# Three plain output pairs instead of two ahead of the pairs by seven products, in three feed-forwards

### Which function is being tuned?

```python
D_MODEL = 1024
D_FF_2 = ((8 * D_MODEL // 3 + 255) // 256) * 256
...
def mod_norm(x, m, i, g):
    return rms_norm_2(x, g) * (1 + m[:, 3 * i + 1, None]) + m[:, 3 * i, None]

def swiglu(h, w1, w2):
    a, b = jnp.split(h @ w1, 2, axis=-1)
    return (jax.nn.silu(a) * b) @ w2

def ffn_sublayer(x, m, i, g, w1, w2):
    return x + HALF_STEP * m[:, 3 * i + 2, None] * swiglu(mod_norm(x, m, i, g), w1, w2)
```

### What was edited?

The plain pairs become three and the pairs by seven products nineteen. The parts are 3, 4, 4, 4, 3 and 4 pairs instead of 2, 4, 4, 4, 4 and 4. The groups in which the 16 activation sums are issued change, a group of four is worked two sums at a time, and the scratch of the sums has two tiles instead of four in each half. Modulation rows go beside three pairs of each part instead of two, and one fewer beside each sweep of the part of three.

```diff
 SUMS = [(m, q) for m in (5, 6, 7, 3) for q in range(4)]
-SUMS_BY = (4, 4, 2, 2, 1, 1, 0, 1, 1)
-PLAIN = 2
+SUMS_BY = (4, 2, 2, 2, 2, 1, 1, 1, 1)
+PLAIN = 3
 HALF = 384
...
 
-    sizes = (PLAIN, 4, 4, 4, 4, 4) if crossed(j, l) else (11, 11)
+    sizes = (PLAIN, 4, 4, 4, 3, 4) if crossed(j, l) else (11, 11)
     return [(sum(sizes[:n]), sizes[n]) for n in range(len(sizes))]
+
+
+def mods_beside(c, number):
+
+    return number - 1 if (c.kt, c.cols) == (3, 256) else number
+
+
+def mods_within(f):
+
+    return f < 3
 
...
                 T2[j, l] = []
-                for n in "hl":
-                    sb(f"pad{n}{j}{l}", [128, 2, T + TC], where=s4)
-                    T2[j, l].append(sb(f"T{n}{j}{l}", [128, 4, HALF], where=s4))
+                for n in "hl" if crossed(j, l) else "":
+                    sb(f"pad{n}{j}{l}", [128, 3, T + TC], where=s4)
+                    T2[j, l].append(sb(f"T{n}{j}{l}", [128, 2, HALF], where=s4))
                 s4.close()
...
             return acts_block(H_, 3 if m == 3 else ACTS[m][0], q)
+
+        def scratch(N, half, m, q):
+
+            n = SUMS.index((m, q))
+            return T2[N][half][:, n % 2, :]
 
...
                     if mods and mod["turn"] is not None:
-                        mod_used(mod_turns[mod["turn"]][3])
+                        mod_used(mods_beside(c, mod_turns[mod["turn"]][3]))
                     yield
...
 
-                    if pos == 4 and f % 2 == 0 and mod["turn"] is not None:
+                    if pos == 4 and mods_within(f) and mod["turn"] is not None:
                         mod_more()
...
                     run_later()
-                    if mods and not c.raw:
-                        mod_step()
+                    if mods and not c.raw and mod["turn"] is not None:
+                        mod_step(mods_beside(c, mod_turns[mod["turn"]][3]))
                     yield
...
                     a, sign, b = ACTS[m]
-                    w.wait_ge(*at("e", N, *(SUMS[n - 4] if n >= 4 else (None,))))
-                    e.tensor_tensor(T2[N][0][:, n % 4, :], acts_operand(N, 0, a, q), acts_operand(N, 0, b, q),
+                    w.wait_ge(*at("e", N, *(SUMS[n - 2] if n >= 2 else (None,))))
+                    e.tensor_tensor(scratch(N, 0, m, q), acts_operand(N, 0, a, q), acts_operand(N, 0, b, q),
                                     ALU.add if sign > 0 else ALU.subtract).then_inc(*done(("t1", N, m, q)))
 
                 def rest(m, q):
-                    t = T2[N][0][:, SUMS.index((m, q)) % 4, :]
+                    t = scratch(N, 0, m, q)
                     w.wait_ge(*at("ehi", N, m, q))
                     e.tensor_tensor(t, t, acts_sum(N, 0, m, q), ALU.subtract).then_inc(*done(("t1rest", N, m, q)))
 
                 def low(m, q):
                     if m != 3:
                         return
-                    n = SUMS.index((m, q))
                     own()
                     w.wait_ge(*at("t2", N, m, q))
                     w.wait_ge(*at("plain", N))
-                    e.tensor_tensor(acts_sum(N, 1, m, q), T2[N][0][:, n % 4, :], T2[N][1][:, n % 4, :], ALU.add).then_inc(
+                    e.tensor_tensor(acts_sum(N, 1, m, q), scratch(N, 0, m, q), scratch(N, 1, m, q), ALU.add).then_inc(
                         *done(("e", N, m, q)))
 
                 def group(some):
+                    if len(some) > 2:
+                        group(some[:2])
+                        group(some[2:])
+                        return
                     for f in (first, rest, low):
...
                             left.pop(0)()
-                    if pos == 4 and f % 2 == 0:
+                    if pos == 4 and mods_within(f):
                         mod_step(1)
...
 
+                if len(some) > 2:
+                    acts_sums(N, some[:2], name)
+                    acts_sums(N, some[2:], name)
+                    return
                 for m, q in some:
                     n = SUMS.index((m, q))
                     a, sign, b = ACTS[m]
                     for k in (2 * q, 2 * q + 1):
                         for s in "xc":
                             w.wait_ge(*at("h", name[s], k))
-                    w.wait_ge(*at("e", N, *(SUMS[n - 4] if n >= 4 else (None,))))
+                    w.wait_ge(*at("e", N, *(SUMS[n - 2] if n >= 2 else (None,))))
                     own()
-                    e.tensor_tensor(T2[N][1][:, n % 4, :], acts_operand(N, 1, a, q), acts_operand(N, 1, b, q),
+                    e.tensor_tensor(scratch(N, 1, m, q), acts_operand(N, 1, a, q), acts_operand(N, 1, b, q),
                                     ALU.add if sign > 0 else ALU.subtract).then_inc(*done(("t2", N, m, q)))
                 for m, q in some:
                     if m == 3:
                         continue
-                    n = SUMS.index((m, q))
                     own()
                     w.wait_ge(*at("t1rest", N, m, q))
-                    e.tensor_tensor(acts_sum(N, 1, m, q), T2[N][0][:, n % 4, :], T2[N][1][:, n % 4, :], ALU.add).then_inc(
+                    e.tensor_tensor(acts_sum(N, 1, m, q), scratch(N, 0, m, q), scratch(N, 1, m, q), ALU.add).then_inc(
                         *done(("e", N, m, q)))
```

More of the change, by code:

```diff
@@ L2031, in acts_sums @@
                     w.wait_ge(*at("plain", N))
-                s_ = T2[N][0][:, SUMS.index((m, q)) % 4, :]
+                s_ = scratch(N, 0, m, q)
                 act(acts_sum(N, 0, m, q), s_, ACT.Copy).then_inc(*done(("ehi", N, m, q)))
```

### What did one profiled run look like?

One profiled execution on the slowest core, in us unless ns is written; L12 is line 12 of the kernel. 1 busy time (PEld: TensorE's weight loads), 2 busy tenths in 40 slices (PEclk: granted clock), 3 DMA queues, 4 the chain that ended last, 5 costly groups with the idle time before them and its releaser, 6 DMA issues. The chain is left out here.

```text
span 3446.8 us, 45858 instructions
## 1 busy us (share of the span) xinstructions
PE 3297.5 (96%) x17982; PEld 2917.9 (85%) x17982; DVE 2518.7 (73%) x4674; ACT 1280.6 (37%) x2273; POOL 644.7 (19%) x669
## 2 busy tenths in 40 slices
PE   7989899999899999999989999989999999999998
PEld 6888678887899998978779999979999977888887
DVE  5576677888888888576698888888888865653333
ACT  4475442323333334334532333433333342433222
POOL 0100011112522221301052222152222213100000
PEclk9999899999999999999999999999999999999999
DMA  5201246564233333523113333323333343123332
GB/s 164 65 22 50 74 147 184 162 187 130 65 116 108 110 108 101 152 84 89 56 50 110 116 98 115 101 65 104 104 100 108 104 122 90 43 79 94 99 97 75
DMA packets 381832, 348.89 MB, mean 101 GB/s; under 512 B 17344, under 2 KB 338240, under 8 KB 381104
## 3 DMA queue, kind: packets, MB, share of 16 engines
q1 hardware_dynamic: 337600, 250.74, 24.0%
q0 software_dynamic: 17232, 46.84, 4.7%
q10 hardware_dynamic: 26784, 48.37, 4.4%
HBM read 339.60 MB, written 2.10 MB: 99 GB/s over the span
## 5 line engine op out<-in xcount | busy, mean ns | idle before, releaser
L797 PE MATMUL ps<-Hh,hib 128*128 128x512 f32 (+2 forms) x2624 | 945.0, 360 | 28.6 <-DVE X L2474 11.5
L797 PE MATMUL ps<-Hl,hib 128*128 128x512 f32 (+2 forms) x2624 | 933.5, 356 | 0.0
L797 PE MATMUL ps<-Hh,lob 128*128 128x512 f32 (+2 forms) x2624 | 933.2, 356 | 0.0
L1558 ACT ACTIVATE hib<-rawb 128x1024 fp32r<-128x1024 f32 (+2 forms) x595 | 508.4, 865 | 609.4 <-PE ps L797 591.6
L2296 DVE TENSOR_TENSOR lob<-rawb,hib 128x1024 fp32r<-128x1024 f32 (+3 forms) x355 | 436.6, 1234 | 401.6 <-ACT hib L1558 399.7
L797 PEld LDWEIGHTS ps<-Hh,hib 128*128 128x128 f32 x2624 | 501.1, 191 | 91.6 <-DVE Hl L2424 14.5
L797 PEld LDWEIGHTS ps<-Hh,lob 128*128 128x128 f32 x2624 | 500.6, 191 | 50.8
L797 PEld LDWEIGHTS ps<-Hl,hib 128*128 128x128 f32 x2624 | 501.7, 191 | 47.6 <-issue 0.5
L797 PE MATMUL ps<-Gha,hib 128*128 128x512 f32 (+1 forms) x704 | 241.6, 343 | 15.7 <-DVE X L2474 4.8
L2298 DVE TENSOR_TENSOR lob<-rawb,hib 128x512 fp32r<-128x512 f32 x240 | 235.1, 989 | 10.6 <-ACT hib L1558 10.3
L797 PE MATMUL ps<-Gha,lob 128*128 128x512 f32 (+1 forms) x704 | 239.8, 341 | 0.0
(11 more groups left out here) (324 smaller groups left out, 5958.4 us busy)
## 6 DMA issues: line engine op xcount, KB each, us to landing
rawb<-in_ffn_w_in SPq DMA_DIRECT2D x120, 512.0 KB, 3.9
rawb<-in_ffn_w_out SPq DMA_DIRECT2D x88, 512.0 KB, 3.4
rawb<-in_w_in SPq DMA_DIRECT2D x74, 512.0 KB, 3.7
rawb<-in_w_ff SPq DMA_DIRECT2D x64, 512.0 KB, 3.7
MRa<-in_w_mod_t ACTq DMA_DIRECT2D x117, 256.0 KB, 3.5
MR<-in_w_mod_t POOLq DMA_DIRECT2D x112, 256.0 KB, 3.5
rawb<-in_ffn_w_in SPq DMA_DIRECT2D x112, 256.0 KB, 3.2
MRb<-in_w_mod_t ACTq DMA_DIRECT2D x59, 256.0 KB, 3.4
```

Source lines behind the costliest of these rows:

```text
L797: return e.matmul(out, lhsT, rhs, start=start, stop=stop)
L1558: return e.activation(out, src, f, **k)
```

### How long did it take before?

| | |
|---|---|
| median of 3 runs | 3448.04 us (3444.6 to 3448.79) |
| profiled execution | 3448.73 us, span 3446.8 us |
| PE busy | 3297.5 us (96%), 17982 matmuls |
| DVE busy | 2518.7 us (73%) |
| ACT busy | 1280.6 us (37%) |
| POOL busy | 644.7 us (19%) |

### What was expected?

TensorE was taken to bound the three feed-forwards, but VectorE the sweeps behind the plain pairs in their openings. The terms 6 - 14 - 7 + 4 = -11 us gave 3437 us, range 3429 to 3447 us.

### Did it help?

About level: a run takes 0.45% less time than it did.

The kernel after took 3431.07 us (median of 5 runs, 3429.78 to 3432.86) against 3448.01 us before (5 runs, 3440.74 to 3448.79): ratio 0.9955, 95% interval 0.9944 to 0.9967, so faster by 0.45%, some 15 us (the interval is 11 to 19 us). The forecast was 3437 us with 3429 to 3447 us.

What follows compares the result with a forecast made beforehand.

Steps and rivals of the forecast that it cites:

- The extra matmuls: Three feed-forwards: a plain pair takes 16.3 us against 14.3 by seven products, 2.0 us more each, 6 us in all.
- What the openings give: Openings of the three feed-forwards: 14 us of TensorE's waits for residual additions go, and 7 us of clock loss.
- 14 us of waits: Sweeps behind the plain pairs: of TensorE's 17.6 us of waits for VectorE's residual additions, 14 us were to go.
- 7 us of clock: Openings of all three feed-forwards: time lost to the lowered granted clock, counted as 7 us to be regained.
- What is given back: New waits from the two-tile scratch and the fifth part's shorter sweeps: 4 us, an estimate no row carries.
- the small scratch that stalls VectorE in front of a weight split: First group of four sums passes through two scratch tiles and stalls VectorE; part of the 4 us of new waits.
- the short sweeps of the fifth part that hide less: Fifth part: its shorter sweeps hide less work; part of the 4 us of new waits.
- The way to the other side: First plain pairs: VectorE waits for GpSimd's sums, old waits only move forward, 6 us of matmuls remain: 3454 us.

### Why was the prediction right, with two terms far off?

The time and the direction came as forecast: 3431 us measured, 3437 us forecast, and within the feed-forwards 12.4 us less against 11 us forecast. The main cause is the one named: behind the two plain pairs VectorE's queue (splits, sums, residual additions) held TensorE, and one more plain pair gives the time that hides it. TensorE's waits for residual additions fell from 17.6 to 1.3 us, and the four sweeps behind the plain pairs, over the three feed-forwards, took 76.0 us instead of 81.1 although they carry half as many matmuls again. The longest of these waits in the kernel before, at the end of the second feed-forward's sweeps:

```profile
1778.26 0.66 PE L797 MATMUL ps<-Hh,hib 128*128 128x384 f32 x1 [4.59 <-DVE X L2474]
```

With the small scratch alone, and no third plain pair, the kernel took 3458.62 us, 17 us more than the kernel before; with the third pair and as many sums in and behind the sweeps as before the change it took 3431.39 us. But two terms of the sum were far too small. Their errors nearly cancelled, and that the net came so near the forecast is luck in the sizes.

- **The extra matmuls: right.** Forecast 6 us. The sweeps of the kernel after run without a wait, with as many matmuls of 512 as of 256 columns, 432 in 76.0 us. At that step the 96 of a plain pair take 16.9 us. A pair by seven products took 14.6 us (175.4 / 12, the last parts before): 2.3 us less, some 6.8 us for three.
- **What the openings give: mis-sized.** The openings are the plain pairs and what follows them, where TensorE waited. Forecast 14 us of waits and 7 us of clock, 21 us. The sweeps after need 76.0 us without a wait, so two thirds of it, 50.7 us, would have done before; they took 81.1, 30.4 us more. The first four pairs by seven products gave 6.1 us more (181.3 to 175.2), so 36.5 us came back. Counted one by one: 17.6 us of waits for additions; about 8.5 us by the granted clock in the sweeps and the first four pairs (0.83 over the 20 us from 880 us, and the two windows below); and, not in the forecast at all, the waits at the first sweep for the last plain pair's gated product and its low half, 6.3 us (1.4, 2.5 and 2.5). The rest, some 4 us, was not followed. The clock's part may be smaller in other runs: in later runs of the kernel before, the time went from 3440.82 us at a mean granted clock of 0.982 to 3449.21 us at 0.979, and the trace is of a run of 3448.73 us. In the kernel after the waits at the first sweep are gone; by the program, the last plain pair is now the third contraction tile of a sweep and so is wanted later. Windows of the kernel before (0.94 and 0.87 are the granted clock):

```profile
1761.80:1788.70 26.90, 21.01 (x111) 19.34 (x111) 25.02 (x36) 6.38 (x13) 18.13 (x13) 0.94 0.25 74
2304.20:2331.10 26.90, 22.53 (x111) 20.51 (x110) 25.02 (x36) 6.39 (x13) 17.55 (x13) 0.87 0.25 74
```

- **What is given back: mis-sized, forecast 4 us, measured 17.3.** The forecast named two mechanisms, the small scratch that stalls VectorE in front of a weight split and the short sweeps of the fifth part that hide less, and both were there. The scratch of two tiles makes VectorE wait for GpSimd within the first group of four sums, and TensorE then waits 2.12 us for the split for the second plain pair instead of 0.94 (timelines below). The plain pairs took 55.3 us more than before (157.1 less 101.8), where three more of them are worth 50.7 (3 x 16.9), so 4.6 us were lost; this wait is 3.7 of them over the three feed-forwards. With the same scratch, but no more than two sums issued at a time, the plain pairs took 148.1 us. The middle lost 3.5 us: 867.7 us against the 933.4 of before less one pair and one contraction tile of sweeps (14.6 + 8.4 us) three times; its cause was not tested. And the last parts lost 9.2 us (184.6 against 175.4): the loss was expected in the short fifth part, and came behind it.

  Timeline of VectorE and of TensorE in the kernel after, second feed-forward, first and second plain pair (in brackets the idle time before an instruction and what ended it), and last the same place of TensorE in the kernel before:

```profile
1722.50 0.56 DVE L2882 TENSOR_TENSOR Thb<-Hh 128x384 f32<-128x384 f32 x1 [0.90 <-POOL Elb L3320]
1723.96 0.56 DVE L2882 TENSOR_TENSOR Thb<-Hh 128x384 f32<-128x384 f32 x1 [0.91 <-POOL Elb L3320]
```

```profile
1733.95 0.50 PE L812 MATMUL ps<-Hh,hib 128*128 128x512 f32 x1 [2.12 <-DVE lob L2311]
```

```profile
1742.91 0.50 PE L797 MATMUL ps<-Hh,hib 128*128 128x512 f32 x1 [0.94 <-DVE lob L2296]
```

  The third and the fourth sum each start only when GpSimd has used up the scratch of the first and the second.

- **Why the last parts lost so much.** Beside the four sweeps of the part of three, VectorE still has eight modulation rows, two operations each, and they are not always short. Timeline of VectorE in the kernel after, behind the fifth part of the second feed-forward:

```profile
2129.43 0.68 DVE L2336 CUSTOM_DVE_ANT_0 MRb<-MRb 128x512 f32<-128x512 f32 x1
2130.05 0.08 DVE L2336 DVE_READ_ACCUMULATOR2_ANT M<- 128x1 f32 x1
2130.05 1.40 DVE L2489 SCALAR_TENSOR_TENSOR X<-ps,CF,X 128x512 f32<-128x512 f32 x2
...
2135.67 1.77 DVE L2336 CUSTOM_DVE_ANT_0 MRb<-MRb 128x512 f32<-128x512 f32 x1
2137.37 0.08 DVE L2336 DVE_READ_ACCUMULATOR2_ANT M<- 128x1 f32 x1
2137.37 1.77 DVE L2336 CUSTOM_DVE_ANT_0 MRb<-MRb 128x512 f32<-128x512 f32 x1
2139.07 0.08 DVE L2336 DVE_READ_ACCUMULATOR2_ANT M<- 128x1 f32 x1
2139.07 1.40 DVE L2489 SCALAR_TENSOR_TENSOR X<-ps,CF,X 128x512 f32<-128x512 f32 x2
2140.39 0.86 DVE L2489 SCALAR_TENSOR_TENSOR C<-ps,CF,C 128x256 f32<-128x256 f32 x2
2141.17 1.28 DVE L2313 TENSOR_TENSOR lob<-rawb,hib 128x512 fp32r<-128x512 f32 x2
```

  There is no gap between these, and TensorE waits for the last line, one wait of 1.83 us in each feed-forward:

```profile
2141.91 0.44 PE L812 MATMUL ps<-Ehb,hib 128*128 128x384 f32 x1 [1.83 <-DVE lob L2313]
```

  Behind the wait the granted clock falls in two of the three feed-forwards; windows of the kernel after from the last sweeps on, in the first, second and third:

```profile
1251.10:1273.00 21.90, 20.07 (x122) 19.75 (x121) 21.80 (x38) 5.53 (x10) 7.20 (x5) 1.00 0.34 102
2129.80:2152.00 22.20, 20.37 (x114) 20.05 (x113) 22.10 (x39) 6.08 (x11) 7.39 (x5) 0.92 0.35 109
2670.00:2692.00 22.00, 20.16 (x112) 19.84 (x112) 21.90 (x39) 6.17 (x11) 6.88 (x5) 0.92 0.35 110
```

  0.08 of 22 us is another 1.8 us, about what the last four pairs took longer in these two: 62.0 and 62.1 us, against 60.5 in the first feed-forward. With one modulation row less beside each of these sweeps and the same number of rows in all, the last four pairs took 58.5, 58.4 and 58.4 us, as in the kernel before. This cause is shown.
- **The way to the other side** was that the small scratch only moves the waits forward, which would have cost 6 us. On its own, with two plain pairs, it does worse than that: 17 us slower, with the low halves of the last sums late for the first part by seven products. With the third pair the plain pairs lose 4.6 us more than before over the three feed-forwards, and the waits behind them are gone.

The sum by what was measured: 6.8 - 36.5 + 4.6 + 3.5 + 9.2 = -12.4 us. The remaining 3 us or so of the timed gain lie outside these stretches; the sweeps behind the last parts took 112.4 us instead of 116.2, for a reason that is not shown. What stays open is how much of the relief in the sweeps is their length, and how much the smaller backlog beside them: both changed with the third pair. In those of the second feed-forward VectorE was busy 24.25 of 26.9 us before and 18.93 of 25.3 after, GpSimd 21.58 us and 10.61. The additions' own width was 7.0 us of the 30.4 us lost in the sweeps, clock included: narrowed to an eighth of their columns in the kernel before, they left the sweeps at 74.1 us.

### What carries over to other kernels?

A scheme that saves matmuls pays only where the engine beside it keeps up: at an opening, where one-time sums pile up, the plainer product that costs TensorE 2.3 us more can be worth several times that (here 36.5 us came back for 6.8 us spent). After moving work from one stretch to another, read the stretch that became shorter, too: here its fixed side work (eight modulation rows) no longer fitted, and 9.2 us went back. And when a net forecast comes true, check its terms one by one, by cutting both traces at the same products: here relief and give-back were off by 15.5 and 13.3 us.

### What did the runs show of the hardware?

An operation of VectorE that reads two tensors of SBUF took far longer here while GpSimd worked: the modulation operation 0.68 us alone and 1.77 us in the timeline of the last parts above, where GpSimd makes weight sums (kernel after):

```profile
2133.66 1.53 POOL L3333 TENSOR_TENSOR SUMb<-rawb 128x512 f32<-128x512 f32 x1 [10.46 <-DVE lob L2313]
2135.27 1.62 POOL L3333 TENSOR_TENSOR SUMb<-rawb,SUMb 128x512 f32<-128x512 f32 x1
2136.97 1.63 POOL L3333 TENSOR_TENSOR rawb<-rawb 128x512 f32<-128x512 f32 x1
```

The residual additions, which read one operand from PSUM, take 1.40 us for two with GpSimd idle (at 2130.05 above) and the same while it works; the timelines of both engines in the kernel after, in its first sweeps:

```profile
1773.83 1.40 DVE L2489 SCALAR_TENSOR_TENSOR X<-ps,CF,X 128x512 f32<-128x512 f32 x2
```

```profile
1773.99 1.02 POOL L3313 TENSOR_TENSOR Tlb<-Hl,Elb 128x384 f32<-128x384 f32 x1 [8.07 <-DVE Hl L2896]
```

The Trainium skill, GPSIMD Engine Reference, section Specifications, says that GpSimd's SBUF interfaces are shared with VectorE and that instructions with two SBUF inputs contend; this trace agrees, with 1.77 against 0.68 us. For a budget of VectorE this means that the same modulation row, two operations, costs 1.2 or 3.4 us from start to start (0.62 or 1.70 us each), by what GpSimd does at that moment.
